# Attention: where TensorE transposes the rotated keys of token tile 1

## The diff under test

Two lines change places in TensorE's program of the attention stage. The transposes of the keys of tile 1, which wait for GpSimd's rotation of them, come behind the query projection of tile 1. No other engine's program changes, and no wait is added or taken away.

```diff
                     queries(1, 0)
                     transpose_qk(0)
+                    queries(1, 1)
                     transpose_qk(1)
-                    queries(1, 1)
                     transpose_qk(2)
                     queries(2, 0, range(0, 2))
                     score(0)
```

## The program it belongs to

```python
x = x + 0.5 * swiglu(rmsnorm(x, ln_ff1[i]), w_ff1_in[i], w_ff1_out[i])
h = rmsnorm(x, ln_mix[i])
x = x + sliding_window_attention(h, positions, attn_w_qkv[j], attn_sinks[j], attn_w_o[j])
x = x + 0.5 * swiglu(rmsnorm(x, ln_ff2[i]), w_ff2_in[i], w_ff2_out[i])
...
def sliding_window_attention(h, positions, w_qkv, sinks, w_o):
    q, k, v = jnp.split(h @ w_qkv, ...)          # 16 query heads, 4 key and value heads, 64 wide
    q, k = apply_rope(q, cos, sin), apply_rope(k, cos, sin)
    s = jnp.einsum('bnqkgd,bnskd->bnkgqs', qb, kw) * scale      # window of 128, masked
    p = jax.nn.softmax(jnp.concatenate([s, sink], axis=-1), axis=-1)[..., :-1]
    o = jnp.einsum('bnkgqs,bnskd->bnqkgd', p, vw)
    return o @ w_o
```

## Where the time went without the edit

| | |
|---|---|
| three runs, us | 952.33, 954.72, 955.31 (median 954.72) |
| span of the profiled execution, us | 952.5 |
| TensorE busy in the span | 937.7 us, 98% |
| VectorE, ScalarE, GpSimd busy | 57%, 46%, 3% |
| chain that ended last | TensorE 94%, VectorE, DMA, ScalarE and GpSimd 1% each |

### One profiled run, no edit

One profiled execution on the slowest core, in us unless ns is written; L12 is line 12 of the kernel. 1 busy time (PEld: TensorE's weight loads), 2 busy tenths in 40 slices (PEclk: granted clock), 3 DMA queues, 4 the chain that ended last, 5 costly groups with the idle time before them and its releaser, 6 DMA issues.

```text
span 952.5 us, 12737 instructions
## 1 busy us (share of the span) xinstructions
PE 937.7 (98%) x4363; PEld 774.3 (81%) x4363; DVE 542.6 (57%) x646; ACT 440.6 (46%) x615; POOL 28.2 (3%) x55
## 2 busy tenths in 40 slices
PE   7999999999999999999999999999999999999997
PEld 6888888888888888888888888888778888888885
DVE  5754554568656545545575454556866574554534
ACT  6553444456435534444354443534565473444432
POOL 1000000000000000000000000000411000000000
PEclk9999999999999999999999999999999999999999
DMA  8756474447644664656456566563440196465631
GB/s 277 255 186 212 147 223 158 155 154 266 221 146 156 189 216 150 213 166 201 145 197 205 180 198 199 162 218 106 156 154 16 48 318 215 151 215 164 199 109 44
DMA packets 122100, 168.81 MB, mean 177 GB/s; under 512 B 8589, under 2 KB 98773, under 8 KB 122069
## 3 DMA queue, kind: packets, MB, share of 16 engines
q1 hardware_dynamic: 121936, 168.35, 54.7%
q10 hardware_dynamic: 132, 0.04, 0.0%
HBM read 167.31 MB, written 1.05 MB: 177 GB/s over the span
## 4 chain that ended last, share of the span: by engine, by line
PE 94%; DVE 1%; DMA 1%; ACT 1%; POOL 1%; issue 1%; SPq 0%; ACTq 0%; DVEq 0%; POOLq 0%
PE acc L1090 30%; PE proj L1074 19%; PE proj L1076 19%; PE proj L1075 19%; PE tp L1134 2%; PE tp L1125 1%; PE tp L1140 1%; DMA raw_in<-in_w_ff_in 1%; PE proj L1272 1%; PE acc L1272 1%; POOL scratch L395 1%; PE acc L1298 1%; PE tp L1298 1%; DVE in_lo L703 0%; ACT gated L457 0%
## 5 line engine op out<-in xcount | busy, mean ns | idle before, releaser
L1074 PE MATMUL proj<-in_hi,xT_hi 128*128 128x512 f32 x848 | 336.9, 397 | 1.0 <-DVE xT_lo L758 0.6
L1076 PE MATMUL proj<-in_hi,xT_lo 128*128 128x512 f32 x848 | 331.4, 391 | 0.0
L1075 PE MATMUL proj<-in_lo,xT_hi 128*128 128x512 f32 x848 | 330.9, 390 | 0.0
L703 DVE TENSOR_TENSOR in_lo<-raw_in,in_hi 128x1024 fp32r<-128x1024 f32 x212 | 251.0, 1224 | 43.5 <-ACT in_hi L420 43.3
L420 ACT ACTIVATE in_hi<-raw_in 128x1024 fp32r<-128x1024 f32 x212 | 212.7, 1051 | 15.7 <-PE proj L1076 6.2
L464 ACT ACTIVATE gated<-proj,rstd 128x256 f32<-128x256 f32 x88 | 41.6, 473 | 363.7 <-PE proj L1076 363.7
L766 DVE SCALAR_TENSOR_TENSOR gated<-proj,rstd,gated 128x256 f32<-128x256 f32 x88 | 42.6, 484 | 274.5 <-ACT gated L464 274.3
L1074 PEld LDWEIGHTS proj<-in_hi,xT_hi 128*128 128x128 f32 x848 | 159.6, 188 | 35.2 <-issue 1.3
L1076 PEld LDWEIGHTS proj<-in_hi,xT_lo 128*128 128x128 f32 x848 | 159.6, 188 | 34.2
L1075 PEld LDWEIGHTS proj<-in_lo,xT_hi 128*128 128x128 f32 x848 | 159.9, 189 | 31.6
L710 DVE TENSOR_TENSOR out_lo<-raw_out,out_hi 128x1024 fp32r<-128x1024 f32 x96 | 114.2, 1230 | 6.1 <-ACT out_hi L428 6.1
(11 more groups left out here) (102 smaller groups left out, 468.4 us busy)
## 6 DMA issues: line engine op xcount, KB each, us to landing
raw_in<-in_w_ff_in SPq DMA_DIRECT2D x352, 256.0 KB
raw_out<-in_w_ff_out SPq DMA_DIRECT2D x88, 512.0 KB, 5.4
raw_in<-in_conv_w_in SPq DMA_DIRECT2D x24, 512.0 KB
raw_in<-in_attn_w_qkv SPq DMA_DIRECT2D x12, 512.0 KB
raw_out<-in_conv_w_out SPq DMA_DIRECT2D x8, 512.0 KB, 5.4
raw_out<-in_attn_w_o SPq DMA_DIRECT2D x8, 512.0 KB, 3.3
x<-in_x SPq DMA_DIRECT2D x2, 512.0 KB, 4.6
scratch<-in_ln_final SPq DMA_DIRECT2D x1, 512.0 KB, 4.2
```

Of the source, the lines that this page charges most:

```text
L703: dve.tensor_tensor(in_lo[:, slot, 2 * q:2 * q + 2, :], raw_in[:, 2 * q:2 * q + 2, :], in_hi[:, slot, 2 * q:2 * q + 2, :].bitcast(F32), AL ...
L1074: pe.matmul(proj[t][:, :], x_hi, in_hi[:, slot, k, :], start=(k == 0), stop=False)
L1075: pe.matmul(proj[t][:, :], x_hi, in_lo[:, slot, k, :], start=False, stop=False)
L1076: last = pe.matmul(proj[t][:, :], x_lo, in_hi[:, slot, k, :], start=False, stop=(k == KD - 1))
```

## On the chip

The edit hardly moved the run time (-0.24%).

The changed kernel takes 952.57 us (median of 12 runs, 952.2 to 953.55), the kernel before 954.93 us (median of 12 as well, 952.33 to 956.13). The ratio is 0.9976, with a 95% interval of 0.9967 to 0.9985: 2.4 us or 0.24% less. The span of the profiled execution went from 952.5 to 950.4 us.

What follows compares the result with a forecast made beforehand. The prediction took TensorE to bound the kernel nearly everywhere. Removing 3.9 us (2.22 us wait, about 1.7 us slow clock), of which about 2.0 us stay gained, gave 952.6 us, range 950.4 to 954.8.

Steps and rivals of the forecast that it cites:

- The sum: TensorE at the keys of tile 1: wait of 2.22 us and 1.7 us of slow clock go, about 2.0 us stay.
- The chain that gives a part back: Late key copy delays ScalarE's output-weight split to near 688, VectorE's low parts to 689; rotation 3 ends near 694.2, as before.
- The wait of the first scores for ScalarE's copy: On TensorE before rotation 3's transposes: some 1.2 us waiting for the copy, which comes behind the delayed split.
- The way to the other side: New waits drop the clock, later weight splits delay the next projection or values; 1.5 us lost beyond the 3.9 regained: 956.2 us.
- the delayed split: ScalarE's split of the output weights, behind the late copy of tile 1's keys, starts near 688 instead of 684.92.
- the whole cap: Rotation 3 on GpSimd ends near 694.2 as before, so its transposes (696.25 before) come forward by 2.1 us, no more.

## Review

### Why the prediction was right, and where it was not

The forecast was 952.6 us, with 0.67 on a change of at most 0.3%; measured were 952.57 us and 0.24% less (by the interval 0.15 to 0.33%).

**Main cause.** In the order of before, TensorE waited 2.22 us for GpSimd's rotation of the keys of tile 1, and its granted clock was 0.56 for 3.9 us behind that wait. The projection of tile 1 needed nothing of what TensorE waited for; placed in the gap, it kept TensorE busy and the clock at 1.00. By the medians the slow clock is the larger lasting part: with the gap filled by useless transposes and nothing moved, the kernel took 953.99 us against 955.48 us (ratio 0.9985, interval 0.9975 to 0.9995), where the change has 0.9976 (0.9967 to 0.9985). As these intervals overlap, the share is rough. In the traces the slow clock cost 1.6 us (7.59 us against 5.99 us for the same transposes and projection).

**The sum held, and some of the closeness is luck.** The forecast took away 3.9 us (2.2 us of waiting, 1.7 us of slow clock) and expected some 2.0 us to stay. The traces show 2.2 and 1.6 us taken away and 1.39 us of new waits, which leaves 2.4 us; 2.2 us are there when the second tile's first eight query heads (rotation 3) are transposed, 2.1 us in the spans. The last tenths are not assigned. That the time came out within 0.03 us of the forecast is chance: single executions of the kernel before lie between 952.3 and 958.3 us, its median was 954.72 us in three runs and 954.93 us in twelve, and the larger gain and the higher median cancelled each other.

**The chain that gives a part back ran as told.** ScalarE's late copy of the keys of tile 1 moved its split of the output weights from 684.92 to 687.93, VectorE's low parts of them took 2.36 us (2.5 us estimated), the products of rotation 3 started at 691.29 and rotation 3 ended at 694.1, as before. The wait of the first scores for ScalarE's copy was over-sized: 1.2 us forecast, 0.78 us measured, 0.61 us in a second profile of the change. The way to the other side, that the new waits drop the clock again, did not come: behind waits of 0.24, 0.78 and 0.37 us it stayed at 1.00.

**The step that missed.** The forecast counted the delayed split only as what holds the gain down, and gave GpSimd's rotation 2 (the first eight query heads of tile 0) no term, though TensorE now needs it right behind the keys of tile 1. It was ready to within 0.24 us, and that only because the split came late. With ScalarE's split put back early and the rest of the change kept, the kernel took 954.66 us (ratio 0.9993): GpSimd's rotation 2 ran beside VectorE's low parts, took 1.63 and 1.69 us for its two additions instead of 0.74 and 0.72 us, and TensorE waited 2.21 us for it, with the clock at 0.56 behind the wait. The late split is what kept VectorE idle while GpSimd worked; the gain rests on that order as well as on the exchange, and the forecast had this part right by luck. Nor is rotation 3 the whole cap: with its products ahead of the low parts, the time stayed at a ratio of 0.9972, and the scores still waited 0.90 us for ScalarE.

**What made the wait.** The forecast named GpSimd's rotation and did not ask why it was late. It was late because VectorE split weights beside it. With these splits behind the products of rotation 2, and TensorE in its old order, each addition of rotation 1 (the keys of tile 1) took 0.46 us instead of up to 1.43 us, the wait was gone and the kernel took 952.51 us against 955.77 us (ratio 0.9968). The Trainium skill, "SBUF — State Buffer", section "Who interferes with whom", states that a VectorE instruction with two inputs in SBUF contends with a GpSimd instruction that reads SBUF. The traces agree: VectorE's subtraction reads both the raw weights and their high parts from SBUF, and GpSimd's additions that start while it runs are slow, 1.4 us against 0.46 us.

### What to carry to other kernels

When the engine that bounds a kernel waits, ask first whether the work behind the wait needs what it waits for; if not, put it in front. Price the wait with the clock behind it: here 2.2 us of waiting brought 1.6 us more. Then look two steps on in the other engines' programs, since a later copy also moves what stands behind it, and look at why the awaited engine is late: one exchange on VectorE removed the same wait at its root.

### What the runs showed of the hardware

- One addition on GpSimd of 128x128 took 0.46 us with VectorE idle, and 1.4 us when it started while VectorE split weights (2.5 us for the first addition of rotation 0, the keys of tile 0). One of 128x256 took 0.74 us with VectorE idle or at the mask and the maxima of the scores, and 1.6 to 1.7 us when it started during a split; one that started 0.08 us ahead of a split took 0.73 us. VectorE paid too: four splits took 5.72 us beside GpSimd's rotation 2, where two with GpSimd idle took 2.36 us.
- Behind waits of 2.22, 2.25 and 2.21 us the granted clock of the stretch was 0.56, 0.60 and 0.56, with matmuls for the most part 0.43 us apart, the lower of the clock's two levels (1.2 GHz), instead of 0.23 us; behind waits of 1.24, 0.90 and 0.78 us it stayed at 1.00.
- The executions of the kernel before in the experiments' rounds spread with their mean granted clock: six at 0.995 took 957.6 us in the mean, 23 at 0.997 took 955.8 us, five at 0.999 took 953.4 us. The 24 executions of the changed kernel lie between 952.2 and 954.8 us, 23 of them at 0.998 or 0.999. A median of few runs of the kernel before can therefore be off by as much as the whole gain.
